# TensorE's attention pieces of a slot placed ahead of that slot's expert group

## The diff under test

On TensorE alone, the steps of attention that belong to a slot are placed ahead of the slot's expert group. The order on VectorE, ScalarE and GpSimd stays, as does every instruction.

```diff
-        def window_order(lead, attend, experts):
+        def window_order(lead, attend, experts, behind=False):
...
                 for slot in range(PAIRS * GROUPS):
-                    if not (lead and w == UNITS and slot >= PAIRS * GROUPS - lead):
+                    if not behind and not (lead and w == UNITS and slot >= PAIRS * GROUPS - lead):
                         next(e)
                         yield
                     while step < STEPS_A and SLOT[step] <= slot:
                         next(a)
                         step += 1
+                        yield
+                    if behind:
+                        next(e)
                         yield
...
-            for _ in window_order(0, attend, experts):
+            for _ in window_order(0, attend, experts, behind=True):
                 pass
```

## The computation

```
q = (t @ w_query)                                  # 8 heads x 2 halves
s = einsum(q, sub_keys); top_s, top_i = top_k(s, 16)
best_s, best_pos = top_k(sums of the two halves, 16)      # 8 heads x 16 = 128 experts a token
gates = softmax(best_s)
act = gelu(einsum('td,ted->te', t, expert_u[experts]))    # rows of 1024 gathered per token
out = einsum('te,ted->td', gates * act, expert_v[experts])
```

## The kernel as it stood

| | |
|---|---|
| time, median of 3 runs | 2906.21 us (2893.71 to 2906.79) |
| profiled execution | 2893.76 us, span 2892.1 us |
| TensorE busy | 2604.5 us (90%) |
| VectorE busy | 1330.6 us (46%) |
| GpSimd busy | 1102.1 us (38%) |
| ScalarE busy | 495.1 us (17%) |
| gathered rows (queue 0) | 539.61 MB |
| loads by hardware queue | 267.29 MB |

### Profiler output for the unedited kernel

How to read it: one execution, slowest core, us unless ns; L and a number is a source line. 1 busy time by engine, 2 the same in 40 slices (tenths; PEclk the granted TensorE clock), 3 DMA queues, 4 the chain that set the end, 5 groups by cost and what they waited for, 6 DMA issues and landing times.

```text
span 2892.1 us, 42843 instructions
## 1 busy us (share of the span) xinstructions
PE 2604.5 (90%) x17022; PEld 2276.9 (79%) x17022; DVE 1330.6 (46%) x3785; ACT 495.1 (17%) x1093; POOL 1102.1 (38%) x1033
## 2 busy tenths in 40 slices
PE   7979999889999889999896778689799999979999
PEld 6878889888899889889886777665378876537887
DVE  1246557567567567556567775423521101352110
ACT  1211231111231011231110000113311101321110
POOL 0027546667566577546676777400000000000000
PEclk9989999999999999999999898999599999959999
DMA  7479999999999999999999999722024452202344
GB/s 287 164 285 395 414 381 376 413 378 406 416 410 412 396 385 403 415 369 378 413 339 397 372 405 375 288 102 99 1 87 146 151 215 97 95 1 89 144 156 149
DMA packets 170071, 809.97 MB, mean 280 GB/s; under 512 B 19820, under 2 KB 21904, under 8 KB 153616
## 3 DMA queue, kind: packets, MB, share of 16 engines
q0 software_dynamic: 147936, 539.61, 47.7%
q1 hardware_dynamic: 21792, 267.29, 24.2%
q10 hardware_dynamic: 144, 0.31, 0.0%
HBM read 806.07 MB, written 1.05 MB: 279 GB/s over the span
## 4 chain that ended last, share of the span: by engine, by line
PE 64%; DMA 11%; POOL 9%; DVE 9%; issue 6%; ACT 1%; DVEq 0%; SPq 0%; ACTq 0%; POOLq 0%
PE ea L597 17%; PE pa L614 14%; PE ea L614 13%; DMA vrow<-in_expert_v,idx 10%; PE pa L430 8%; POOL urow L1605 5%; POOL vrow L1605 4%; PE pa L519 4%; DVE rstd L1444 2%; DVE urow L1393 2%; PE s L456 1%; PE pa L438 1%; PE ob L733 1%; DMA urow<-in_expert_u,idx 1%; PE s L762 1%
## 5 line engine op out<-in xcount | busy, mean ns | idle before, releaser
L597 PE MATMUL ea<-diag,vrow 128*128 128x128 f32 x8192 | 991.9, 284 | 160.7 <-DMA vrow<-in_expert_v,idx 154.0
L597 PEld LDWEIGHTS ea<-diag,vrow 128*128 128x128 f32 x8192 | 976.1, 201 | 176.3 <-issue 169.9
L1605 POOL DMA_INDIRECT urow<-in_expert_u,idx x512 | 529.5, 1034 | 548.1 <-DVE dots L1393 236.5
L1393 DVE CUSTOM_DVE_ANT_0 urow<-urow,h2n 128x1024 f32<-128x1024 f32 x512 | 604.5, 1222 | 143.9 <-DMA urow<-in_expert_u,idx 140.2
L1605 POOL DMA_INDIRECT vrow<-in_expert_v,idx x512 | 569.2, 1112 | 188.3 <-issue 145.8
L614 PE MATMUL pa<-hT,wring 128*128 128x272 f32 x960 | 236.4, 406 | 24.3 <-DVE hT L1460 24.3
L614 PEld LDWEIGHTS pa<-hT,wring 128*128 128x128 f32 x960 | 188.7, 197 | 67.4 <-DVE hT L1460 26.0
L430 PE MATMUL pa<-hA,wring 128*128 128x128 f32 x2048 | 237.5, 278 | 0.5 <-DVE hA L1186 0.5
L430 PEld LDWEIGHTS pa<-hA,wring 128*128 128x128 f32 x2048 | 235.1, 195 | 1.3 <-issue 1.3
L614 PE MATMUL ea<-hT,wring 128*128 128x272 f32 x960 | 225.1, 393 | 0.0
L614 PEld LDWEIGHTS ea<-hT,wring 128*128 128x128 f32 x960 | 182.2, 190 | 38.3 <-issue 0.8
(11 more groups left out here) (244 smaller groups left out, 2136.0 us busy)
## 6 DMA issues: line engine op xcount, KB each, us to landing
wring<-in_weights SPq DMA_DIRECT2D x126, 2048.0 KB, 8.9
urow<-in_expert_u,idx POOLq DMA_INDIRECT x512, 9.4
vrow<-in_expert_v,idx POOLq DMA_INDIRECT x512, 10.4
area<-in_const POOLq DMA_DIRECT2D x1, 1544.0 KB, 6.6
xT<-in_x SPq DMA_DIRECT2D x1, 1024.0 KB, 5.9
out_x<-xT SPq DMA_DIRECT2D x1, 1024.0 KB, 4.6
cols<-in_cols POOLq DMA_DIRECT2D x2, 274.0 KB, 7.7
urow<-bias_scratch POOLq DMA_DIRECT2D x1, 512.0 KB, 6.4
```

The lines of the kernel that those rows point to most:

```text
L597: m = pe.matmul(EA[c // 4][:, (c % 4) * P:(c % 4 + 1) * P], vrow[:, b, c * P:(c + 1) * P], diag[:, b, :], start=False, stop=final and c % ...
L1393: dve.tensor_tensor_reduce(out=urow[:, b, :], in0=urow[:, b, :], in1=h2n[:, u % 2, :], scale=1.0, scalar=0.0, op0=ALU.mult, op1=ALU.add, a ...
L1605: pool.indirect_dma_start(out=rows[:, b, :], out_offset=None, in_=table, in_offset=bass.IndirectOffsetOnAxis(ap=idx[:, k % 2, col:col + 1] ...
```

## Forecast, written ahead of the run

The prediction took the DMA row rate in the three shared stretches as the bound: 2906 - 32 (faster rows) + 12 (uncovered wait for diagonals) = 2886 us, range 2850 to 2930 us.

## On the chip

The change makes the kernel slower: 2954.82 us against 2897.04 us (medians of 8 runs each), ratio 1.02, 95% interval 1.0181 to 1.022, about 58 us. The profiled execution has a span of 2950.8 us.

What follows compares the result with a forecast made beforehand.

Steps and rivals of the forecast that it cites:

- Rows set the pace in the shared stretches: Where attention and experts share the core, row traffic at 387 to 404 GB/s limits; TensorE has 90 us to spare.
- half of the loss: In the slower case, half of the loss on TensorE's path is absorbed, giving about 2930 us.
- VectorE waits less and rows come earlier, 32 us: VectorE waits less for scores and keys; first and third shared stretches reach the second's 404 GB/s, saving 32 us.
- The gate products cover most of the diagonals' wait, 12 us: TensorE meets VectorE's four diagonals, 1.26 us in each of 33 slots, 42 us; gate products beside it leave 12 us.
- The strongest way to slower: VectorE's top-16 work behind the diagonals no longer hidden: 84 us lost, 32 us won, 2958 us at worst; slower 0.27.

## Afterwards

### Why the prediction was wrong

**The cause.** The loss is TensorE standing behind VectorE's search for the next experts in slots 9 to 11 of each shared window (a window is 32 slots, each with one group of experts and some steps of attention). With the order turned in these three slots alone the old kernel took 2953.93 us, ratio 1.0198, against 1.02 for the whole change; with the search behind VectorE's attention steps the changed kernel took 2906.11 us, ratio 1.0036; with the three slots put back, 2908.52 us, ratio 1.0057. In the trace these nine slots grew from 125.6 to 193.4 us, by 67.8 us, of which TensorE stood 52.8; with the search moved they took 130.7 us.

**The mechanism.** TensorE's order is one queue: whatever stands behind a wait, waits. An expert group of 7.4 us with its rows there used to stand in front of the wait for probabilities, and VectorE's work for the group ahead (in slot 9 diagonals 0.9 us, search 5.8 us) was done meanwhile. Turned, that group stands behind the wait, and diagonals and search come first. In slots 10 and 11 they cannot start until the group before is multiplied, because the diagonals' buffers are two groups deep (slot 10 of the first window: the group ends at 363.45 us, the diagonals start at 363.56); in slot 9 VectorE was still at the dot products of the group ahead, until 341.3 us, 2.7 us after TensorE's group had ended. TensorE had 2.7 us of scores and gate products to do there and then stood 8.51 us. The Trainium skill says the same of the queues ("PSUM — Partial Sum Buffer", Engine vs sequencer instructions: VectorE's queue is strictly first in, first out, and products start in program order); the trace agrees, with group 9's last v tile landed at 345.1 us and its first product at 355.89 us.

**"Rows set the pace in the shared stretches": held.** With half of the gate products left out, TensorE had about 16 us of products less in each window, and the windows changed by -2.5, +2.0 and -3.6 us. (The medians fell by 26 us, the traces by 16.5: 9.2 in unit 0, which runs alone, 4.1 in the windows, 3.2 behind them; the other 10 are not placed.) But rows set the pace only as long as they are asked for. A stalled TensorE gives no v buffers back: GpSimd's wait for them went from 32.9 to 305.2 us, and the 40 us from the first stall on ran at 346 GB/s with the DMA engines 0.89 taken, for 410 and 1.03 before. Nor did TensorE have time to spare just there: before the change it was busy 77.67 of the 80 us from 340 to 420 us, while the forecast counted 90 us over all three stretches. So being limited by rows did not absorb the stall, as half of the loss was thought to be.

**"VectorE waits less and rows come earlier, 32 us": right in kind, too large.** GpSimd's wait for dot products fell from 232.5 to 6.1 us, and alone bought nothing while TensorE stood. With the search out of the way and the first slot in the old order, the kernel took 2880.58 us, 0.54% under before, and the three shared stretches ran at 397, 404 and 393 GB/s for 392, 404 and 387: the second did not gain, as assumed, and the others went less than half of the way to 404. By its trace the shared windows won 5.5 us in all for the 32 forecast; most of what it won lies in the last window, which has no attention. That run also moves the search, which in the old order costs 0.53%, so what the earlier attention is worth by itself is not separated.

**"The gate products cover most of the diagonals' wait, 12 us": the step that failed.** The forecast took VectorE's four diagonals (1.26 us) as what TensorE would meet in each slot that turns probabilities, 42 us in 33 slots, and counted 12 us of them as left over. The gate products do cover most of that: with the search moved and the diagonals left in front, TensorE's wait for probabilities was 13.0 us in all, and the nine slots took 5 us more than before. (The program turns probabilities in 24 slots, not 33, which makes 30 us of diagonals.) The step that failed is that the sum put the search at nothing, though it stands right behind the diagonals in the program and the trace of the kernel before has its price, 5.8 us in slot 9: of the 67.8 us that the nine slots lost, moving the search took away 63. The forecast spread one small wait over 33 slots; the loss was in nine, 7.5 us each.

**The strongest way to slower was the right one, its number luck.** It named the search and gave 2906 + 84 - 32 = 2958 us at worst; 2954.82 us were measured. Its terms do not hold one by one: it had 42 us for the diagonals and 42 for the search, where the nine slots show about 5 and 63, and a gain of 32 us that no run showed; and 2906 us was the median of three runs, where eight gave 2897.04. A slower kernel was given a chance of 0.27, and the range ended at 2930 us.

**A second, smaller stall.** At the start of each window attention's first sum waits for squares that ScalarE makes behind its gelu of the group ahead: 38.9 us in all. With the search already moved, giving the first slot of each window its old order took the kernel from ratio 1.0036 to 0.9946.

### What to carry to other kernels

Before the order of one engine is turned, list for each point at which it waits for a partner in the same step what that partner's own program has in front of it there, search and bookkeeping included, and whether the work put behind the wait used to hide it. A partner that ran one group ahead was an aid here only while the waiting engine had a group of its own to do first. Price the slots with heavy extra work one by one: nine slots of 96 held the whole loss here, and a mean over the window did not show where it lay.

### What the runs showed of the hardware

A stall can cost more than its length: TensorE stood 52.8 us in nine slots, and these grew by 67.8. Part of the difference is the clock. It fell while TensorE stood for 8.51 us: from 350 to 356 us the engine was granted 0.50 of it (the lower of its two levels, 1.2 GHz for 2.4), and the same eight gate products took 3.78 us for 2.05, the scores 1.22 for 0.70: 2.25 us on these alone. How much of the 15 us is the clock in all was not worked out. The Trainium skill tells of such a gate, which goes by how busy the engine has been of late ("TensorE: Matmul & The Clock Gate", What's actually happening); the trace agrees with its two levels.

A mean rate of the DMA engines tells little of short hunger, and the hunger comes late. Across a stretch of 440 us their share fell only from 1.01 to 0.97 and the rate from 404 to 383 GB/s. Within the first window they ran at 410 GB/s while TensorE stood for the first time (342 to 350 us), and at 134 GB/s, 0.48 taken, from 380 to 390 us, with the third stall.
